# First chunk of the token projection: a buffer per piece, all loads at once, and 40 identity turns before the first matmul

### Which function is being tuned?

```python
D_MODEL, SEQ = 1024, 2048
proj = x @ w_in                       # x (1, 2048, 1024), fp32
(c_q, c_kv, k_rope, gate_a, q_b, k_b, v_b, gate_b, q_m, gate_m) = jnp.split(proj, IN_OFFSETS, axis=-1)
kv_a = (_rms_norm(c_kv, kv_a_gain) @ w_kv_b)        # c_kv: 128 wide
k_pe = _rope(k_rope.reshape(b, s, 1, 32), pos)      # k_rope: 32 wide
# A) latent attention, causal softmax   B) stick-breaking attention over k_b, v_b (8 heads of 64)
# M) cross-attention into 256 memory tokens; gates, branch projections, merge, output projection
out = merged @ w_out
return _layer_norm(DEEPNORM_ALPHA * x + out, ln_gain, ln_bias)
```

### What was edited?

The first chunk gets raw buffers of its own: `x_first` and `wk_first` hold all of its x and of the key weights, in the place of `x_hi[1]` and `x_lo[1]`, which the second chunk needs later. The pieces of the rest of the weights get four buffers. SyncE then issues all loads of the first chunk with no wait between them. Of the eight slices k the first two are pieces of their own, and three pieces of two follow. The host lays out x as chunk, partition, slice, column, and the two weight arrays as partition, slice, column, so that a piece is one run in memory for each partition. TensorE begins with 40 transposes of the identity into a bank of PSUM that the keys' fourth block takes afterwards with a start flag.

```diff
-    XS, WS = 2, 2
+    XS, WARM = 2, 40
     KP = KT // 2
-    w_raw = c.at(196, "kv_w_raw", [P, WS, 2, TOKW])
+    FIRST = [(0, 1), (1, 2), (2, 4), (4, 6), (6, 8)]
+    NF = len(FIRST)
+    w_raw = c.at(196, "kv_w_raw", [P, 2, 2, TOKW])
+    x_first = c.at(90, "x_first", [P, KT, CH])
+    wk_first = c.at(106, "wk_first", [P, KT, FEAT])
+    wt_raw = [w_raw[:, 0], w_raw[:, 1], c.at(214.5, "wt_raw2", [P, 2, TOKW])[:], c.at(78, "wt_raw3", [P, 2, TOKW])[:]]
...
     def sync(sp):
         def load_x(g):
             n, kp = divmod(g, KP)
-            if g >= XS:
-                sp.wait_ge(x_low, g - XS + 1)
-            sp.dma_start(x_raw[:, g % XS], xT[2 * kp:2 * kp + 2, :, n * CH:(n + 1) * CH
-                                              ].rearrange("k p s -> p k s")).then_inc(x_loaded[g % XS], 16)
-
-        def load_w(m):
-            kp = m % KP
-            cols = slice(0, FEAT) if m < KP else slice(FEAT, KVW)
-            if m >= WS:
-                sp.wait_ge(w_low, m - WS + 1)
-            sp.dma_start(w_piece(m)[0], w_kv_in[2 * kp:2 * kp + 2, :, cols].rearrange("k p f -> p k f")
-                         ).then_inc(w_loaded[m % WS], 16)
-
+            if g < KP + XS:
+                sp.wait_ge(w_low, NF + KP)
+            else:
+                sp.wait_ge(x_low, NF + g - KP - XS + 1)
+            sp.dma_start(x_raw[:, g % XS], xT[n, :, 2 * kp:2 * kp + 2]).then_inc(x_loaded[g % XS], 16)
+
+        for m, (a, b) in enumerate(FIRST):
+            sp.dma_start(x_first[:, a:b], xT[0, :, a:b]).then_inc(x_first_loaded[m], 16)
+            sp.dma_start(wk_first[:, a:b], w_keys_in[:, a:b]).then_inc(w_loaded[m], 16)
         for kp in range(KP):
-            load_x(kp)
-            load_w(kp)
+            sp.dma_start(wt_raw[kp], w_rest_in[:, 2 * kp:2 * kp + 2]).then_inc(w_loaded[NF + kp], 16)
         sp.dma_start(gain[:], kv_gain).then_inc(tables, 16)
         sp.dma_start(cs, cs_keys).then_inc(tables, 16)
-        for kp in range(KP):
-            load_w(KP + kp)
         for g in range(KP, KP + XS):
             load_x(g)
...
     def tensor(pe):
+        pe.wait_ge(ident_ready, 1)
+        for _ in range(WARM):
+            pe.transpose(kps[3][:, 0:P], ident, ident)
         for n in range(NCH):
             u = n % 2
             for k in range(KT):
-                pe.wait_ge(x_low, KP * n + k // 2 + 1)
+                pe.wait_ge(x_low, x_pieces_done(n, k))
                 if n == 0:
-                    pe.wait_ge(w_low, k // 2 + 1)
+                    pe.wait_ge(w_low, x_pieces_done(n, k))
...
-        for kp in range(KP):
-            split_x(0, kp)
-            split_w(kp)
-        for kp in range(KP):
-            split_w(KP + kp)
+        for m in range(NF):
+            split_first(m)
+            split_w(m)
+        for kp in range(KP):
+            split_w(NF + kp)
...
-        "xT": x.T.reshape(KT, P, S),
-        "w_kv": np.concatenate([k_b, v_b, c_kv, k_rope], axis=1).reshape(KT, P, KVW),
+        "xT": x.T.reshape(KT, P, NCH, CH).transpose(2, 1, 0, 3),
+        "w_keys": k_b.reshape(KT, P, FEAT).transpose(1, 0, 2),
+        "w_rest": np.concatenate([v_b, c_kv, k_rope], axis=1).reshape(KT, P, TOKW).transpose(1, 0, 2),
```

More of the change, by code:

```diff
@@ L126, in wait_stores, with project_tokens @@
             engine.wait_ge(self.v_stored[u], 16 * TT // 2)
-def project_tokens(c, sig, xT, w_kv_in, kv_gain, cs_keys, cs, kb, vb, lat, banks, early, early_loaded, splits, ring,
-                   eps, sq):
-    XS, WS = 2, 2
+def project_tokens(c, sig, xT, w_keys_in, w_rest_in, kv_gain, cs_keys, cs, kb, vb, lat, banks, early, early_loaded, splits, ring,
+                   eps, sq, ident, ident_ready):
+    XS, WARM = 2, 40
     KP = KT // 2
-    w_raw = c.at(196, "kv_w_raw", [P, WS, 2, TOKW])
+    FIRST = [(0, 1), (1, 2), (2, 4), (4, 6), (6, 8)]
[4 more added lines that the diff above has]
+    wt_raw = [w_raw[:, 0], w_raw[:, 1], c.at(214.5, "wt_raw2", [P, 2, TOKW])[:], c.at(78, "wt_raw3", [P, 2, TOKW])[:]]
     wk_hi, wk_lo = c.at(122, "wk_hi", [P, KT, FEAT], F32R), c.at(138, "wk_lo", [P, KT, FEAT], F32R)
@@ L153, in project_tokens @@
     x_loaded = [c.sem(f"x_loaded{i}") for i in range(XS)]
-    w_loaded = [c.sem(f"kv_w_loaded{i}") for i in range(WS)]
+    x_first_loaded = [c.sem(f"x_first_loaded{i}") for i in range(NF)]
+    w_loaded = [c.sem(f"kv_w_loaded{i}") for i in range(NF + KP)]
     x_high, x_low = c.sem("x_high"), sig.x_low
@@ L168, in w_piece, with x_pieces_done @@
     def w_piece(m):
-        kp = m % KP
+        if m < NF:
+            ks = slice(*FIRST[m])
+            return wk_first[:, ks], wk_hi[:, ks], wk_lo[:, ks]
+        kp = m - NF
         ks = slice(2 * kp, 2 * kp + 2)
-        if m < KP:
-            return w_raw[:, m % WS, :, 0:FEAT], wk_hi[:, ks], wk_lo[:, ks]
-        return w_raw[:, m % WS], wt_hi[:, ks], wt_lo[:, ks]
+        return wt_raw[kp], wt_hi[:, ks], wt_lo[:, ks]
+    def x_pieces_done(n, k):
+        if n == 0:
+            return 1 + min(i for i in range(NF) if k < FIRST[i][1])
+        return NF + KP * (n - 1) + k // 2 + 1
     def sync(sp):
@@ L202, in sync @@
             if n == NCH - 1:
-                sp.wait_ge(x_low, NCH * KP)
+                sp.wait_ge(x_low, NF + (NCH - 1) * KP)
                 for u in range(ring.RAW):
@@ L245, in tensor @@
                         if T == 0 and half == 0:
-                            pe.wait_ge(w_low, KP + k // 2 + 1)
+                            pe.wait_ge(w_low, NF + k // 2 + 1)
                         out = tps[T % 2][half][:, 0:cols.stop - cols.start]
@@ L264, in scalar, with split_first @@
     def scalar(act):
+        def split_first(m):
+            ks = slice(*FIRST[m])
+            act.wait_ge(x_first_loaded[m], 16)
+            act.activation(x_hi[0][:, ks], x_first[:, ks], ACT.Copy).then_inc(x_high, 1)
         def split_x(n, kp):
             g = KP * n + kp
-            act.wait_ge(x_loaded[g % XS], 16 * (g // XS + 1))
+            act.wait_ge(x_loaded[g % XS], 16 * ((g - KP) // XS + 1))
             if n >= 2:
@@ L273, in split_w @@
             raw, hi, _ = w_piece(m)
-            act.wait_ge(w_loaded[m % WS], 16 * (m // WS + 1))
+            act.wait_ge(w_loaded[m], 16)
             act.activation(hi, raw, ACT.Copy).then_inc(w_high, 1)
+        for m in range(NF):
+            split_first(m)
+            split_w(m)
         for kp in range(KP):
-            split_x(0, kp)
-            split_w(kp)
-        for kp in range(KP):
-            split_w(KP + kp)
+            split_w(NF + kp)
         act.wait_ge(sig.consts, 3)
-        act.wait_ge(w_low, 2 * KP)
+        act.wait_ge(w_low, NF + KP)
         for n in range(NCH):
@@ L321, in vector, with split_first @@
     def vector(dve):
+        def split_first(m):
+            ks = slice(*FIRST[m])
+            dve.wait_ge(x_high, m + 1)
+            dve.tensor_tensor(x_lo[0][:, ks], x_first[:, ks], as_f32(x_hi[0][:, ks]), ALU.subtract
+                              ).then_inc(x_low, 1)
         def split_x(n, kp):
             g = KP * n + kp
-            dve.wait_ge(x_high, g + 1)
+            dve.wait_ge(x_high, NF + g - KP + 1)
             dve.tensor_tensor(x_pair(x_lo, n, kp), x_raw[:, g % XS], as_f32(x_pair(x_hi, n, kp)),
@@ L331, in split_w @@
             dve.tensor_tensor(lo, raw, as_f32(hi), ALU.subtract).then_inc(w_low, 1)
+        for m in range(NF):
+            split_first(m)
+            split_w(m)
         for kp in range(KP):
-            split_x(0, kp)
-            split_w(kp)
-        for kp in range(KP):
-            split_w(KP + kp)
+            split_w(NF + kp)
         dve.wait_ge(tables, 32)
-        dve.wait_ge(w_low, 2 * KP)
+        dve.wait_ge(w_low, NF + KP)
         for n in range(NCH):
@@ L1943, in build @@
         tok, qry, att = TokenSignals(c), QuerySignals(c), AttentionSignals(c)
-        tokens = project_tokens(c, tok, a["xT"], a["w_kv"], a["kv_gain"], a["cs_keys"], cs_keys, kb, vb, lat,
+        tokens = project_tokens(c, tok, a["xT"], a["w_keys"], a["w_rest"], a["kv_gain"], a["cs_keys"], cs_keys, kb, vb, lat,
                                 (score + [o_flat], [job, turn_flat]), early, early_loaded, splits, ring, eps[0],
-                                token_sq)
+                                token_sq, ident[:], ident_ready)
         chain = queries_chain(c, qry, tok, lat, q_gain, cs_own, ident, ident_ready, (cT_hi, cT_lo, rope_keys),
```

### What does the profiler show before the change?

The page is one execution under the profiler, slowest core; times in us unless marked ns, Lnnn a source line. Parts: engine busy times, 40 slices in busy tenths (PEclk is TensorE's granted clock), DMA queues, the critical chain, the costliest instruction groups (busy, mean ns, idle before and its releaser), DMA issues. The chain is left out here.

```text
span 684.6 us, 10457 instructions; the slowest of 8 cores (677.3 to 684.6 us)
## 1 busy us (share of the span) xinstructions
PE 621.1 (91%) x4124; PEld 574.2 (84%) x4124; DVE 406.0 (59%) x681; ACT 321.8 (47%) x574; POOL 157.9 (23%) x114
## 2 busy tenths in 40 slices
PE   3999999999999999699999997889898988978983
PEld 2889899899899898589999996879888887978962
DVE  3453043043054584765666659989899957478544
ACT  4343033033043675545545476767677746354312
POOL 0000000000000000001010113798878842012840
PEclk9999999999999999999999999999999999999997
DMA  7787264863452423710010066367767325942411
GB/s 208 215 196 191 62 185 126 270 186 97 118 154 69 138 94 120 201 60 32 31 32 1 32 188 182 135 174 216 215 185 243 127 93 184 292 168 97 152 32 62
DMA packets 43168, 95.19 MB, mean 139 GB/s; under 512 B 2864, under 2 KB 19632, under 8 KB 40560
## 3 DMA queue, kind: packets, MB, share of 16 engines
q1 hardware_dynamic: 43120, 94.53, 46.6%
HBM read 76.69 MB, written 17.83 MB: 138 GB/s over the span
## 5 line engine op out<-in xcount | busy, mean ns | idle before, releaser
L694 POOL TENSOR_TENSOR ring_w_lo<-ring_w_raw,ring_w_hi 128x1024 fp32r<-128x1024 f32 x16 | 41.9, 2620 | 409.0 <-ACT ring_w_hi L688 408.9
L721 PE MATMUL job<-xo_hi,ring_w_hi 128*128 128x256 f32 x352 | 104.1, 296 | 5.4 <-POOL ring_w_lo L694 4.7
L722 PE MATMUL job<-xo_lo,ring_w_hi 128*128 128x256 f32 x352 | 100.1, 284 | 0.0
L723 PE MATMUL job<-xo_hi,ring_w_lo 128*128 128x256 f32 x352 | 100.1, 284 | 0.0
L721 PEld LDWEIGHTS job<-xo_hi,ring_w_hi 128*128 128x128 f32 x352 | 68.0, 193 | 8.5 <-POOL ring_w_lo L694 5.7
L722 PEld LDWEIGHTS job<-xo_lo,ring_w_hi 128*128 128x128 f32 x352 | 68.1, 193 | 1.0
L1413 POOL TENSOR_TENSOR w<-w,sb_keep 128x512 f32<-128x512 f32 x40 | 61.5, 1547 | 30.7 <-DVE sb_keep L1336 17.2
L694 DVE TENSOR_TENSOR ring_w_lo<-ring_w_raw,ring_w_hi 128x1024 fp32r<-128x1024 f32 x42 | 60.0, 1434 | 13.8 <-ACT ring_w_hi L688 13.6
L723 PEld LDWEIGHTS job<-xo_hi,ring_w_lo 128*128 128x128 f32 x352 | 67.7, 192 | 0.0
L688 ACT ACTIVATE ring_w_hi<-ring_w_raw 128x1024 fp32r<-128x1024 f32 x58 | 61.1, 1057 | 7.6 <-PE job L79 3.9
L1065 PE MATMUL turn<-ident,w 128*128 128x128 f32 x320 | 48.9, 275 | 8.8 <-POOL w L1413 4.4
(11 more groups left out here) (352 smaller groups left out, 1745.0 us busy)
## 6 DMA issues: line engine op xcount, KB each, us to landing
ring_w_raw<-in_w_gate SPq DMA_DIRECT2D x24, 512.0 KB, 4.2
ring_w_raw<-in_w_last SPq DMA_DIRECT2D x21, 512.0 KB, 4.4
ring_w_raw<-in_w_own SPq DMA_DIRECT2D x20, 512.0 KB, 3.5
x_raw<-in_xT SPq DMA_DIRECT2D x16, 512.0 KB, 6.2
vb<-v_stage SPq DMA_DIRECT2D x16, 512.0 KB, 3.7
sb_v<-vb SPq DMA_DIRECT2D x8, 1024.0 KB, 6.7
sb_k<-kb SPq DMA_DIRECT2D x14, 512.0 KB, 8.2
kb<-kv_w_raw SPq DMA_DIRECT2D x8, 512.0 KB, 4.5
```

Source lines behind the costliest of these rows:

```text
L694: dve.tensor_tensor(lo, self.raw[u % self.RAW], as_f32(hi), ALU.subtract).then_inc(self.low_done[u % 2], 1)
L721: pe.matmul(bank, wh, xh, start=(k == 0), stop=False)
L722: pe.matmul(bank, wh, xl, start=False, stop=False)
L723: mm = pe.matmul(bank, wl, xh, start=False, stop=(k == KT - 1))
```

### How long did it take before?

| | |
|---|---|
| time, median of 3 | 687.01 us (686.97 to 688.26) |
| time of the profiled execution | 686.37 us |
| its span (slowest core) | 684.6 us (cores 677.3 to 684.6) |
| TensorE matmul busy | 621.1 us, 91% |
| VectorE busy | 406.0 us, 59% |
| ScalarE busy | 321.8 us, 47% |
| GpSimd busy | 157.9 us, 23% |
| DMA | 95.19 MB, 139 GB/s mean |

### Did it help?

The kernel now needs 0.75% less time.

The changed kernel takes 0.9925 times the time of before (95% interval 0.9905 to 0.9946), which is 5.2 us less than 687.0. Executions in which one die ran longer at a lower clock are left out of all ratios here. The profiled execution took 682.26 us. Its slowest core has a span of 680.5 us, against 684.6 before, and the spans now lie between 671.2 and 680.5.

A forecast was written before the change was run, and what follows sets the result against it. The prediction took TensorE's back-to-back matmuls to bound the first 235 us, apart from weight waits. Its terms, 1.8 + 2.8 + 0.8 - 0.3 = 5.1, rounded up to 5.4, took 687.0 to 681.6 us; range 679.5 to 684.0.

The forecast's parts named there:

- All that is gained ahead of the first chunk's end reaches the end: First 235 us: TensorE waits only 10.6 us and 1.5 us for weights, so earlier gains last unless a later wait intervenes.
- The turns end near 8.8 and set the start, 1.8 us gained: Start of the key matmuls: 40 identity turns, not the data, set it at 8.8 instead of 10.65, about 1.8 us gained.
- The low clock, 2.8 us, is regained whole: Key matmuls up to 16.33 us: 14 slow ones cost about 2.8 us, all regained as turns keep TensorE busy beforehand.
- The token weights' wait, 0.8 of 1.5 us gained: Token weights in the first chunk: four pieces queued at once, ready at 34 against a need near 33, 0.8 us gained.
- Feeding the keys costs 0.3 us: Middle of the key part: second pair ready at 14.5 us against a need at 14.2, a loss of 0.3 us.
- Longer runs in memory, 0.3 us: Loads of the first chunk: the sum of 5.1 us was rounded up to 5.4 for longer runs in memory.
- The rival, that loads queued at once land late and leave a gap in which the clock falls: First pieces, eight cores sharing memory: nothing gained, 687.5 us; chance given for within 0.2%: 0.05.
- The terms add: First chunk: start, clock, token wait and feeding summed as 1.8 + 2.8 + 0.8 - 0.3 = 5.1 us.

### Why was the prediction right in its sum and wrong in its terms?

The main cause of the gain is that the first chunk's loads no longer wait for free buffers, which also makes halved first pieces worth having. Before the change, each load waited for a split to free one of two buffers, and the last token weights (those of values, latent and rotary part) were ready at 36.4 to 40.4 us. With all loads queued they are ready at 30.4 to 32.6, and TensorE asks for them later than that. Two kernels with halved first pieces, the old layout in memory and no turns show what the queueing does: with two buffers and each load waiting, the time is 1.0081 times that of before, with a buffer per piece and all loads at once 0.9942 times, 1.4% or 9.5 us apart. That is more than the whole gain, since halved pieces in two buffers cost 5.6 us against the kernel before. Built up step by step, the gain is 1.8 us with own buffers, all loads at once and long runs but whole first pieces (0.9974, interval 0.9953 to 0.9994), 2.3 us more with the halves, and 1.0 us more with the turns. The last two steps have overlapping intervals; for the halves the traces agree, with the second chunk 2.3 us earlier on the mean, and for the turns they show 0.3 us.

The forecast was 681.6 us from 687.0, 5.4 us less; measured were 5.2 us less. Point by point:

- *All that is gained ahead of the first chunk's end reaches the end.* Borne out within about 1 us. In the two profiled executions the second chunk begins 3.9 us earlier on the mean over the cores (65.1 to 61.2) and the cores end 4.9 us earlier (681.6 to 676.6); the slowest core ends 4.1 us earlier (684.6 to 680.5).
- *The turns end near 8.8 and set the start, 1.8 us gained.* Right in kind, mis-sized. The 40 turns took 6.54 us from 1.63 on, where the forecast had some 7.2: they started about 0.21 us apart at first and 0.11 apart towards the end, as the clock rose among them. The first matmul followed at 7.92 on the slowest core, with its operands ready at 6.79 and not at 7.8. That is 2.7 us earlier than 10.65.
- *The low clock, 2.8 us, is regained whole.* This step failed. The slow matmuls did vanish from the trace (13 on core 4, 0.2 us each), but with only the turns left out the ratio is 0.9940 against 0.9925: about 1.0 us, intervals overlapping. Without turns the first matmul starts about 1 us earlier, since nothing stands between it and its operands, and on one core of each neighbouring pair slow matmuls fill time in which the next piece would be waited for anyway.
- *The token weights' wait, 0.8 of 1.5 us gained.* Mis-sized: all of it went. The last piece had landed by 28.96 and was ready at 31.9 on the slowest core; the forecast had 31 and 34.
- *Feeding the keys costs 0.3 us.* Mis-sized: TensorE waited 2.3 us for key weights on the slowest core, 2.7 us on core 0 and 3.1 us on cores 4 and 6. On cores 1, 3, 5 and 7 it waited 0.9 us or less.
- *Longer runs in memory, 0.3 us.* The terms add up to 5.1, and 5.4 was called a rounding for this. No row stood behind it, and no gain is seen: with halved pieces, all loads at once and no turns, the ratio is 0.9940 with the long runs and 0.9942 with the old layout.
- *The rival, that loads queued at once land late and leave a gap in which the clock falls.* Only in part. The first weights landed earlier (copied from 5.43 us on and not from 8.19), later pieces came late on four of the eight cores, and no matmul of the first chunk's keys was slow.
- *The terms add.* This is the deeper error. The earlier start and the clock were counted as gains in themselves. With the turns alone added to the kernel before, the ratio was 1.0019 (0.9991 to 1.0047). With halved pieces alone it was 1.0081. In the kernel before, TensorE waits only 1.5 us for the last token weights, but the loads behind that wait go by buffers, copies and subtractions and not by TensorE. With the turns alone, a core with all keys at full clock waited 3.6 us for the last piece instead of 0.8, and ran on at a low clock for some 3 us. With the halves alone the loads themselves came later, the last piece at 37.2 to 44.7 us. Only with the buffers do the halves bring 2.3 us, and the turns 1.0 us by these runs.

The ledger of core 4, before and after, shows how wrong terms made a right sum. The start is 3.2 us earlier (10.65 to 7.49), 13 matmuls are 0.2 us faster each (2.6), the token wait is gone (1.5), and new waits of 3.1 us for pieces are taken off: 4.2 us as the sum of rounded terms, and its second chunk does begin 4.0 us earlier (66.4 to 62.4). A start and a token wait undercounted by 2.1 us together stood against a feed loss undercounted by 2.8. That these errors nearly cancelled is luck.

On the clock, the rows of each slowest core show 0.63 us a matmul up to 16.3 us before the change, and 0.39 from the second key matmul on after it, when TensorE has turned identities for 6.5 us: the 1.2 GHz level gives way to 2.4 GHz after activity. The Trainium skill, "TensorE: Matmul & The Clock Gate", section "What's actually happening", says that the throttled state is the default and that activity releases it. The trace agrees. The granted clock printed for a stretch does not show this: for 10 to 15 us on the slowest core before the change, where every matmul took 0.63 us or more, it is 1.00 (busy us of the engines, PEclk, DMA share, GB/s):

```profile
10.00:15.00 5.00, 4.35 (x10) 3.47 (x11) 2.95 (x3) 2.31 (x3) 0.00 (x0) 1.00 0.92 268
```

### What carries over to other kernels?

A short wait can hide a long chain: before pricing what a faster start or a faster engine brings, ask when the last piece of that stage would be ready if the engine took no time at all. Here that was 36 to 40 us with two buffers, and of the changes tried only the buffers made it earlier. Smaller pieces in the same two buffers made it worse (a ratio of 1.0081), because the next loads are issued later and less is on its way: 174 GB/s from 10 to 15 us on one core, against 330 with all loads queued. Price changes that meet in one stage together, on the stage's last wait, and not one by one.

### What did the runs show of the hardware that was not expected?

- A long clock cut came mostly in kernels with the turns. With turns, two or four cores had a mean clock of 0.91 to 0.94 in 6 of 6 executions with a buffer per piece and the old layout, in 3 of 12 of the kernel before with turns, and in 1 of 8 of the changed kernel (703.6 us). In kernels with a buffer per piece or halved pieces but no turns it was 1 of 31 (with whole first pieces, 711.3 us), and none of 43 executions of the kernel before took between 693 and 731 us. A deeper cut, to a mean of 0.82 to 0.90 and some 730 us, is something else: it came in single executions of the kernel before too. In the two profiled executions with the first kind of cut the granted clock was 0.81 from between 14 and 18 us to between 175 and 179, and TensorE got through 242 matmuls in 50 us (120 to 170 us), where an uncut core of the same execution did 285. The Trainium skill, on the page "TensorE: Matmul & The Clock Gate", section "Seeing it yourself", tells of a peak-current limiter at 13/16 of the clock, which is 0.8125, and says that it takes a whole die. The measured 0.81 agrees with the level; the extent doesn't hold throughout: in one of the two profiled executions it was cores 0 to 3, a whole die, but in the other cores 0, 1, 6 and 7 had it and 2 to 5 did not, and in most executions every core's mean clock over the whole kernel was 0.95 or more. The measurement decides. What brings the cut on stays open. The old layout alone does not: with it, halved pieces and no turns, none of 7 executions had the cut, and the kernel before with turns, which has the short runs too, showed it in 3 of 12. That the turns do is likely but not shown for each chip: on the one chip where both kinds ran, it was 9 of 18 executions with turns and 1 of 20 without.
- With all loads at once, one core of each neighbouring pair gets its second piece of weights late: on cores 0, 2, 4 and 6 ScalarE could copy it at 9.9 to 11.4 us, on 1, 3, 5 and 7 at 8.9 to 9.4. Without the turns the late ones were 1, 3, 4 and 7. What decides between the two was not tried.
- After a TensorE wait of 3.6 us the clock was low: the 320-column matmuls behind it took 0.47 us instead of 0.31. After waits of 2.2 us the row was mixed: in the changed kernel no matmul behind one was slow, and without the turns seven were, from 1.3 us behind the wait on.
- The clock rose during the turns themselves. On core 2 of the changed kernel they took 0.42 us each up to about 4.5 us and 0.27 us each from 5.8 us on.
